# A hybrid attention layer on eight cores: a new order of the front, with the first tiles, the first weight chunk and the norm row's copy in halves

**Trace summary.** One profiled execution on the slowest core, in us unless ns is written; L12 is line 12 of the kernel. 1 busy time (PEld: TensorE's weight loads), 2 busy tenths in 40 slices (PEclk: granted clock), 3 DMA queues, 4 the chain that ended last, 5 costly groups with the idle time before them and its releaser, 6 DMA issues.

```text
span 317.5 us, 4861 instructions; the slowest of 8 cores (314.6 to 317.5 us)
## 1 busy us (share of the span) xinstructions
PE 304.0 (96%) x1823; PEld 267.6 (84%) x1823; DVE 222.5 (70%) x408; ACT 204.5 (64%) x342; POOL 42.9 (14%) x40
## 2 busy tenths in 40 slices
PE   8689999999999999999999999999999999998992
PEld 6589988889988888887899999889999888786771
DVE  2769971648978877988688837656813556887994
ACT  3669865645554554947683674888644377897752
POOL 2020510000000001000000063330033100446400
PEclk9899999999999999999999999999999999999997
DMA  7838684200212240412413251522306306999901
GB/s 177 286 91 312 219 233 166 66 3 0 86 49 68 66 159 22 132 68 79 148 51 123 73 194 67 200 67 68 117 17 199 132 2 180 279 291 310 309 23 68
DMA packets 16361, 41.26 MB, mean 130 GB/s; under 512 B 1665, under 2 KB 7969, under 8 KB 16210
## 3 DMA queue, kind: packets, MB, share of 16 engines
q1 hardware_dynamic: 14832, 37.03, 36.9%
q0 software_dynamic: 1008, 2.83, 2.9%
q10 hardware_dynamic: 498, 1.09, 1.1%
HBM read 40.42 MB, written 0.52 MB: 129 GB/s over the span
## 4 chain that ended last, share of the span: by engine, by line
PE 82%; DVE 7%; ACT 5%; DMA 2%; issue 2%; SPq 0%; ACTq 0%; DVEq 0%
PE ps L574 20%; PE ps L576 20%; PE ps L575 20%; PE ps L783 6%; PE ps L752 6%; PE ps L740 3%; PE ps L739 3%; DMA raw<-in_w_chunks 2%; PE ps L594 2%; DVE wl L1036 1%; ACT ka L879 1%; DVE kb L1056 1%; PE ps L697 1%; DVE pt L1249 1%; ACT prob L994 0%
## 5 line engine op out<-in xcount | busy, mean ns | idle before, releaser
L574 PE MATMUL ps<-wh,xh 128*128 128x256 f32 (+1 forms) x224 | 71.1, 317 | 3.0 <-DVE xl L1189 2.1
L575 PE MATMUL ps<-wl,xh 128*128 128x256 f32 (+1 forms) x224 | 69.5, 310 | 0.0
L576 PE MATMUL ps<-wh,xl 128*128 128x256 f32 (+1 forms) x224 | 69.5, 310 | 0.0
L848 ACT ACTIVATE wh<-raw 128x1024 fp32r<-128x1024 f32 x48 | 49.8, 1055 | 17.2 <-PE ps L576 13.0
L574 PE MATMUL ps<-xh,wh 128*128 128x512 f32 (+2 forms) x136 | 52.5, 386 | 0.1
L576 PE MATMUL ps<-xh,wl 128*128 128x512 f32 (+2 forms) x136 | 51.4, 378 | 0.0
L575 PE MATMUL ps<-xl,wh 128*128 128x512 f32 (+2 forms) x136 | 51.3, 377 | 0.0
L1036 DVE TENSOR_TENSOR wl<-raw,wh 128x1024 fp32r<-128x1024 f32 x39 | 48.5, 1249 | 3.2 <-ACT wh L848 3.1
L574 PEld LDWEIGHTS ps<-wh,xh 128*128 128x128 f32 x224 | 42.8, 191 | 5.9 <-DVE xl L1189 2.3
L576 PEld LDWEIGHTS ps<-wh,xl 128*128 128x128 f32 x224 | 42.7, 191 | 2.3
L575 PEld LDWEIGHTS ps<-wl,xh 128*128 128x128 f32 x224 | 42.8, 191 | 1.8
(11 more groups left out here) (214 smaller groups left out, 481.4 us busy)
## 6 DMA issues: line engine op xcount, KB each, us to landing
raw<-in_w_chunks SPq DMA_DIRECT2D x50, 512.0 KB, 4.1
xt<-in_x SPq DMA_DIRECT2D x8, 512.0 KB, 6.2
over_h<-in_w_chunks SPq DMA_DIRECT2D x6, 512.0 KB, 6.7
over_l<-in_w_chunks SPq DMA_DIRECT2D x6, 512.0 KB, 7.3
w<-in_w POOLq DMA_DIRECT2D x1, 1024.0 KB, 10.5
table<-in_tab_slc POOLq DMA_DIRECT2D x1, 512.0 KB, 3.8
table<-in_tab_dil ACTq DMA_DIRECT2D x1, 512.0 KB, 4.0
x_own<-in_x POOLq DMA_DIRECT2D x1, 512.0 KB, 4.2
```

What stands on the lines that cost most here:

```text
L574: nc.tensor.matmul(dst, lh, rh, start=first, stop=False, skip_group_check=True)
L575: nc.tensor.matmul(dst, lh, rl, start=False, stop=False, skip_group_check=True)
L576: return nc.tensor.matmul(dst, ll, rh, start=False, stop=last, skip_group_check=True)
L848: nc.scalar.activation(high, given, ACT.Copy).then_inc(s_wh, 1)
```

**Starting point.**

- time, median of 3 runs: 318.56 us
- time of the profiled execution: 319.22 us
- its span, slowest core (core 1): 317.5 us
- spans of the eight cores: 314.6 to 317.5 us
- TensorE busy: 304.0 us, 96%
- VectorE busy: 222.5 us, 70%
- ScalarE busy: 204.5 us, 64%
- granted TensorE clock of core 1, 10 to 15 us: 0.87
- the same, 15 to 20 us: 0.79
- longest waits of core 1's TensorE before 30 us: 2.1 us for the low part of the first tile, 1.1 for the first constant, 0.8 for the low part of the second tile
- ScalarE's wait for the first weight chunk, core 1: 2.09 us

**Task.**

```python
def rmsnorm(x, g):
    xf = x.astype(jnp.float32)
    y = xf * lax.rsqrt(jnp.mean(xf * xf, axis=-1, keepdims=True) + RMS_EPS)
    return (y * g.astype(jnp.float32)).astype(x.dtype)

def hybrid_layer(xn, w_in, ...):
    proj = jnp.einsum('bsd,dc->bsc', xn, w_in)       # xn: 1024 tokens x 1024, w_in: 1024 x 5912
    q_n, kv_n, g_n, z_n, qkv_d, z_d, mg = jnp.split(proj, offs, axis=-1)
    o_nsa = nsa_attention(q_n, kv_n, sigmoid(g_n), ...) * silu(z_n)
    o_dil = dilated_attention(qkv_d ...) * silu(z_d)
    merged = sigmoid(mg)[:, :, 0] * (o_nsa @ w_br_nsa) + sigmoid(mg)[:, :, 1] * (o_dil @ w_br_dil)
    return merged @ w_out

def reference(x, norm_g, ...):
    for layer in range(DEPTH):                       # DEPTH = 1
        xn = rmsnorm(h, norm_g[layer])
        h = h + hybrid_layer(xn, w_in[layer], ...)
    return rmsnorm(h, final_g)
```

**Change tried.** Nothing of the computation changes. The words of the front stand in a new order, with 38 F where there were 14 (F stands at the beginning as before, 7 of them ahead of GB; behind GB 31 instead of 7). ScalarE copies the norm row in two halves, right after the first sum of squares. The first weight chunk is split in two halves, and so are the normalization and the splitting of the first two token tiles (of the first only, before); the new word XU is the second half of a tile's split. The first loads wait for one another: the first chunk for an early memset of GpSimd, the next ones so that three are in flight behind the first tile.

```diff
 ORDER = """
-F F F NM0 F F F F GB Wl SQ0 F Wh F GC XT0 F F NM1 SQ1 F Wl F VN7:0 F Wh XT1 VN7:1 SQ2 NM2 NM3 SQ3 E VN3:0 XT2 E VN3:1 SQ4 NM4
+F F F NM0 F F F F GB SQ0 GC F F F F F F F F F F XT0 Wl F Wh XU0 F F F F F F F F F F F F SQ1 NM1 Wl VN7:0 F F F F F F F F Wh XT1 XU1 VN7:1 SQ2 NM2 NM3 SQ3 E VN3:0 XT2 E VN3:1 SQ4 NM4
...
+HALVED = 2
...
# SyncE
+                def landed(word):
                     n = int(word[1:])
+                    if word[0] == "w":
+                        return s_raw[RAW[n]], 16 * RAW[:n + 1].count(RAW[n])
+                    return s_x[n % 3], 16 * (n // 3 + 1)
+
+                for j, word in enumerate(LOADS):
+                    n = int(word[1:])
+                    if j == 1:
+                        sp.wait_ge(s_pad, 1)
+                    if 2 <= j <= 6:
+                        sp.wait_ge(*landed(LOADS[max(0, j - 3)]))
...
# TensorE, turn_tile(n)
-                        pe.wait_ge(s_xn_half, 1)
+                    if n < HALVED:
+                        pe.wait_ge(s_xn_half, n + 1)
...
-                        if n == 0 and k == KT // 2:
+                        if n < HALVED and k == KT // 2:
                             last.then_inc(s_turn_half, 1)
-                            pe.wait_ge(s_xn, 1)
+                            pe.wait_ge(s_xn, n + 1)
...
# TensorE, VN
+                        if c == 0 and t == OWN:
+                            pe.wait_ge(s_wl_half, 1)
+                        else:
+                            pe.wait_ge(*low_cut(c))
...
+                            if c == 0 and t == OWN and k == 2:
+                                pe.wait_ge(*low_cut(c))
...
# ScalarE, cut_high(c)
+                    if c == 0:
+                        nc.scalar.activation(high[:, 0:2, :], given[:, 0:2, :], ACT.Copy).then_inc(s_wh_half, 1)
+                        nc.scalar.activation(high[:, 2:4, :], given[:, 2:4, :], ACT.Copy).then_inc(s_wh, 1)
+                        return
...
# ScalarE, GC
+                        act.wait_ge(s_xn_half, 1)
+                        nc.scalar.activation(norm_gb[:, 0:HALF], ps[:, 4, :], ACT.Copy)
                         act.wait_ge(s_xn, 1)
-                        nc.scalar.activation(norm_gb[:, :], ps[:, 4:6, :].rearrange("p b c -> p (b c)"), ACT.Copy).then_inc(s_const, 1)
+                        nc.scalar.activation(norm_gb[:, HALF:D], ps[:, 5, :], ACT.Copy).then_inc(s_const, 1)
...
# ScalarE, XT and XU
+                        if n < HALVED:
+                            act.wait_ge(s_turn_half, n + 1)
+                            nc.scalar.activation(xh[:, 0:4, t * P:(t + 1) * P], ps[:, bank, :].rearrange("p (k t) -> p k t", t=P), ACT.Copy).then_inc(s_xh_half, 1)
                             continue
...
+                    elif step[0] == "XU":
+                        n = step[1]
+                        t, bank = TILE_ORDER[n], 3 + 2 * (n % 2)
+                        act.wait_ge(s_turn, n + 1)
+                        nc.scalar.activation(xh[:, 4:8, t * P:(t + 1) * P], ps[:, bank, :].rearrange("p (k t) -> p k t", t=P), ACT.Copy).then_inc(s_xh, 1)
...
# VectorE, normed(n); XT, XU and the first chunk's low part are in halves in the same way
+                    if n < HALVED:
+                        for b, done in ((0, s_xn_half), (1, s_xn)):
+                            cols = slice(b * HALF, (b + 1) * HALF)
+                            nc.vector.scalar_tensor_tensor(xn[n % 2][:, cols], xt[n % 3][:, cols], stat[:, 2, n:n + 1], norm_gb[:, cols],
+                                                           ALU.mult, ALU.mult).then_inc(done, 1)
+                        return
```

More of the change, by code:

```diff
@@ L389, in program @@
         s_wh, s_wl, s_used, s_unit, s_eh = (sem(n) for n in ("s_wh", "s_wl", "s_used", "s_unit", "s_eh"))
+        s_wh_half, s_wl_half = sem("s_wh_half"), sem("s_wl_half")
         s_free = [sem(f"s_free{b}") for b in range(NBANK)]
@@ L498, in load_chunk @@
                     sp.dma_start(loaded(c), w_chunks[c].rearrange("p (i c) -> p i c", c=QUARTER)).then_inc(s_raw[RAW[c]], 16)
-                for word in LOADS:
+                def landed(word):
                     n = int(word[1:])
+                    if word[0] == "w":
[7 more added lines that the diff above has]
+                        sp.wait_ge(*landed(LOADS[max(0, j - 3)]))
                     if word[0] == "w":
@@ L649, in dense @@
                         t = u[1]
-                        if t == OWN and part == 0:
-                            pe.wait_ge(s_xl_half, 1)
+                        n = TILE_ORDER.index(t)
+                        if n < HALVED and part == 0:
+                            pe.wait_ge(s_xl_half, n + 1)
                         else:
-                            pe.wait_ge(s_xl, TILE_ORDER.index(t) + 1)
+                            pe.wait_ge(s_xl, n + 1)
                         c = unit_chunk(u, part)
                         high, low = high_low(c)
-                        pe.wait_ge(*low_cut(c))
+                        if c == 0 and t == OWN:
+                            pe.wait_ge(s_wl_half, 1)
+                        else:
+                            pe.wait_ge(*low_cut(c))
                         rows = slice(t * P, (t + 1) * P)
                         for k in range(part * KT // 2, (part + 1) * KT // 2):
+                            if c == 0 and t == OWN and k == 2:
+                                pe.wait_ge(*low_cut(c))
                             cols = slice(k % 4 * 2 * P, (k % 4 + 1) * 2 * P)
@@ L1033, in cut_low @@
                 def cut_low(c):
+                    given, high, low = cut_operands(c)
+                    if c == 0:
+                        dve.wait_ge(s_wh_half, 1)
+                        nc.vector.tensor_tensor(low[:, 0:2, :], given[:, 0:2, :], high[:, 0:2, :].bitcast(f32), ALU.subtract).then_inc(s_wl_half, 1)
+                        dve.wait_ge(s_wh, 1)
+                        nc.vector.tensor_tensor(low[:, 2:4, :], given[:, 2:4, :], high[:, 2:4, :].bitcast(f32), ALU.subtract).then_inc(s_wl, 1)
+                        return
                     dve.wait_ge(s_wh, c + 1)
-                    given, high, low = cut_operands(c)
                     nc.vector.tensor_tensor(low, given, high.bitcast(f32), ALU.subtract).then_inc(s_wl, 1)
@@ L1185, in _ @@
                         t, bank = TILE_ORDER[n], 2 + 2 * (n % 2)
[L1186 to L1190, removed]
+                        if n < HALVED:
+                            dve.wait_ge(s_xh_half, n + 1)
+                            nc.vector.tensor_tensor(xl[:, 0:4, t * P:(t + 1) * P], ps[:, bank, :].rearrange("p (k t) -> p k t", t=P),
+                                                    xh[:, 0:4, t * P:(t + 1) * P].bitcast(f32), ALU.subtract).then_inc(s_xl_half, 1)
                             continue
@@ L1194, in _ @@
                                                 xh[:, :, t * P:(t + 1) * P].bitcast(f32), ALU.subtract).then_inc(s_xl, 1)
+                    elif step[0] == "XU":
+                        n = step[1]
+                        t, bank = TILE_ORDER[n], 3 + 2 * (n % 2)
+                        dve.wait_ge(s_xh, n + 1)
+                        nc.vector.tensor_tensor(xl[:, 4:8, t * P:(t + 1) * P], ps[:, bank, :].rearrange("p (k t) -> p k t", t=P),
+                                                xh[:, 4:8, t * P:(t + 1) * P].bitcast(f32), ALU.subtract).then_inc(s_xl, 1)
                     elif step[0] == "GW":
```

**After the run.** The kernel needs nearly the same time, 0.41% more.

The changed kernel takes 319.62 us (median of 6 runs, 319.37 to 319.89) against 318.44 us (317.88 to 319.16) for the kernel before beside it: a ratio of 1.0041, 95% interval 1.0021 to 1.0061. It is slower, by about 1.2 us, and its runs lie closer together (0.52 us between the fastest and the slowest, against 1.28).

What follows compares the result with a forecast made beforehand. TensorE, 96% busy, was taken as the bound, so delay of the third tile's transposes reaches the end nearly whole. The slowest core loses some 0.4 us, quick ones 1: 318.6 + 0.5 = 319.1 us, 8 in 10 between 317.5 and 320.3.

Steps and rivals of the forecast that it cites:

- TensorE's queue is in order, so fillers delay ready work: TensorE's front: 24 added filler matmuls, 0.22 us each, run in order ahead of the first and second tiles' transposes.
- The sum up to the third tile: Front, core 1: fillers from 7.28, second tile's transposes near 16.7, third's sum of squares 18.2 to 18.4, transposes about 21.3 us.
- The evenness: Core 1's front: the 2.09 us wait for the first weight chunk and the 0.79 clock from 15 to 20 us go.
- What the quick cores lose: Front of quick cores, from core 4: third tile's transposes near 20 us instead of 18.98, a loss of 1 us.
- The step from the slowest core to the time: The slowest core sets the time and loses only some 0.4 us; 318.6 + 0.5 gives 319.1 us.
- the likeliest outcome by the chances: Whole kernel time within 0.3% of before, chance 0.43; slower by over 0.3% had 0.35, faster 0.22.
- That the first tile comes earlier: Front: the earlier first tile, with the early norm row copy and the halves, gains about 1 us ahead of the fillers.
- The gain of about 1 us that the queue hides: Front: earlier first tile, early norm row copy and halves all gain about 1 us, but the queue of fillers hides it.
- The strongest way to the other side: Fillers cheaper than summed, full clock everywhere: slowest core falls from 317.5 to 315.4 us, time 317.3; faster by over 0.3%: 0.22.

**Why the prediction was right in its mechanism, and what it sized wrong.**

The change made the kernel slower because it put 24 filler matmuls into TensorE's queue, a good part of them ahead of work that was ready. The proof is in three runs. The fillers alone, added to the kernel before, took it to 319.97 us (ratio 1.0048, 1.0032 to 1.0063), as far as the whole change did (319.62 us; 1.0041, 1.0021 to 1.0061). The changed kernel with the old number of fillers took 317.68 us (ratio 0.9973, 0.9952 to 0.9994), 1.9 us less than with the new. And the changed kernel with seven fillers less, ahead of the second tile's transposes, took 318.37 us: these seven were worth 1.2 us of time and 1.56 us of the third tile's start.

**TensorE's queue is in order, so fillers delay ready work: right.** On the slowest core of the changed kernel the first tile was normalized at 8.46 us and transposed from 9.74, the second at 15.50 and transposed from 16.73, each behind a row of fillers. By the Trainium skill, "TensorE: Matmul & The Clock Gate", section "Architectural detail: the array is 16× 32×32, not 1× 128×128", TensorE's queue can draw a weight load ahead of running matmuls, while ScalarE and VectorE are strict. The trace agrees for TensorE: the weight load of the first transpose starts at 9.63 us, when the last filler still runs, 0.11 us ahead of the transpose; the transposes themselves overtook no filler.

**The sum up to the third tile: right in size, and to 0.1 us by some luck.** For a late core the forecast had the second tile's transposes near 16.7, the third tile's sum of squares at 18.2 to 18.4 and its transposes at about 21.3 us. They came at 16.73, 18.34 and 21.39 on core 7. But the sum began at 7.28 us, when the fillers behind the norm row's broadcast had started on core 1 of the kernel before; on core 7 they started at 7.51, and the way from there to the second tile's transposes took 9.22 us instead of the 9.4 summed, so that two small errors cancel. For a quick core the forecast had 17.1 for the sum of squares and near 20 for the transposes; core 4 had 17.10 and 20.15. A filler was taken as 0.22 us; ten of them, from 7.51 us to the start of the transposes at 9.74, make 0.22 each.

**The evenness (the wait for the first weight chunk and the lower clock go): right as far as it went.** The wait is gone. The granted clock from 10 to 20 us is 1.00 on all cores; before, it had been lower only on core 1, with 0.87 and 0.79. The spans of the cores lie within 1.5 us instead of 2.9 in the profiled executions; the median over the six executions of the changed kernel is 1.6 us, over 43 of the kernel before 2.2. Evenness of the clock did not need so many fillers in the front: with the old number the granted clock from 10 to 20 us was 1.00 on all cores of the profiled execution too.

**What the quick cores lose: too small.** It was put at 1 us, from core 4. The quickest span rose by 2.0 us: core 7 of the kernel before, which began to split its first weight chunk at 6.69 us, had its third tile's transposes at 17.87, and with the new queue no core had them before 19.90. This step did not set the time, as another core is slowest.

**The step from the slowest core to the time: the mis-sized term.** The forecast let the slowest core lose about 0.4 us and added 0.5 to the median, 318.6, for 319.1 us; measured are 1.2 us of time. The 0.4 was worked out on core 1 of the profiled execution, which took 319.22 us and is not typical. That core had the lower clock for a stretch, and its third tile's transposes started 11.85 us after the split of the first weight chunk, against 10.97 on six other cores: an estimated 0.9 us from the clock, which the change wins back only where it was lost. Without it the core's span of 317.5 us would be 316.6 by that estimate, and 316.6 is also the median of the slowest spans over 43 other executions of the kernel before; only in 13 of them was the slowest core one with a mean clock of 0.990 or less. The changed kernel's slowest span has a median of 318.1 us. So the slowest core typically lost about 1.5 us of span, not 0.4. No trace of a typical execution exists, so that its loss lies in the front is inferred, from the way behind the third tile's transposes, which takes nearly the same in both kernels (296.4 to 296.9 us before; 296.7 to 296.9 on six cores after, 297.5 and 297.8 on two). The time of 319.62 us is inside the range given, but the likeliest outcome by the chances, within 0.3%, did not come: it was slower by 0.41%.

**That the first tile comes earlier: no effect.** The first tile's sum of squares starts at 4.05 to 5.41 us over the cores where the other loads wait for it, and at 4.27 to 5.55 in the kernel before. Taking the waits among the loads out changed nothing with all the fillers (319.66 against 319.62 us), and nothing with the old number of fillers (a ratio of 0.9969 to the kernel before without the waits, 0.9973 with them).

**The gain of about 1 us that the queue hides: right, and it is there to be had.** With the old number of fillers the new order and the halves give 0.27% to 0.31%, 0.9 to 1.0 us under the kernel before. The traces show how the pace changes. In the kernel before, ScalarE was idle for 0.65 to 2.48 us for the first weight chunk on every core, and the third tile's transposes followed its split by 10.97 us on six of them. With the new order, the old number of fillers and no waits among the loads, ScalarE waits for that chunk on no core, and on seven of the eight cores the third tile's transposes follow the first tile's sum of squares by 13.05 or 13.06 us instead. How much of the gain is the order and how much the halves was not tried. Under the full queue a little of it is left: the whole change takes 0.3 us less than the fillers alone.

**The strongest way to the other side** was that fillers are cheaper than summed and that the full clock brings every core to 315.4 us. The fillers cost what was summed, and the clock was full; it was not enough, as the queue held every core back. What a kept clock is worth is only suggested: of the 43 executions of the kernel before, the 13 whose slowest core had a mean clock of 0.990 or less have a median of 319.1 us, the other 30 one of 318.3. With the old number of fillers in the changed kernel, the three executions with such a core (317.98 to 318.75 us) are 0.6 to 1.7 us above the quickest four (317.04 to 317.37), but one of 319.08 us had none. Without the waits among the loads as well, none of ten executions had such a core, so that clock can be kept without the added fillers.

**What to carry to other kernels.**

A filler that keeps TensorE's clock is free only while nothing behind it in the queue is ready. The 24 added ones hold the queue for some 5.3 us (an estimate, 0.22 us each) and cost 1.2 us of time in the kernel before (319.97 us against 318.7 beside it) and 1.9 us in the changed one; the seven that stood wholly ahead of ready work cost their full price in the third tile's start. So compare where the work's data are ready with where the work starts. When fillers and a real shortening of a chain come together, time the shortening with the old fillers first; here the same edit was worth -0.3% without the added ones and +0.4% with them. When the time is that of the slowest of several cores, ask how typical the profiled slow core is before its loss is added to the median: here it had lost 0.9 us to something that most executions did not have.

**What the runs showed that had not been expected.**

TensorE's pace doubled at very different moments, which the start of the fillers behind the norm row's broadcast shows. The four records of the broadcast matmul start at 4.18 to 4.58 us on every core of every run; they took 3.39 us on core 7 of the changed kernel, whose first filler behind them started at 7.51, and 1.88 us on core 2 of the kernel before:

```profile
4.21 1.88 PE L796 MATMUL ps<-table,mix_nsa 128*128 128x512 f32 x4
5.93 0.61 PE L791 MATMUL ps<-mix_nsa 128*128 128x128 f32 x4
```

Over all runs that first filler started anywhere from 5.90 to 7.51 us, though TensorE had done the same work up to there. A record of filler takes some 0.22 us from 1.13 to 4.28 us and 0.11 behind the broadcast; this ratio of two is that of the two levels of the clock, 1.2 and 2.4 GHz, although the granted clock of the stretches reads 1.00 there throughout. By the Trainium skill, "TensorE: Matmul & The Clock Gate", section "What's actually happening", the array starts throttled and activity releases it; the rows' durations agree, the granted clock of the first stretch does not show it. In the profiled execution of the changed kernel this moment decides which core is slowest: on six of the eight cores the span follows the end of the broadcast (6.01 us and 316.6 on core 6, 7.51 us and 318.1 on core 7). Cores 4 and 5 (6.27 and 6.40 us, 317.9 and 317.8) lost some 0.6 to 1.1 us more behind the third tile; on core 4, 0.70 us of it is a wait of TensorE for VectorE at 281 us that the others do not have, and on core 5 the cause stays open.

With the order and the halves but few fillers and no waits among the loads, the arrival of the first tile moves into that place: on seven of the eight cores the third tile's transposes start 13.05 or 13.06 us after the first tile's sum of squares, which starts at 4.23 to 5.58 us. On core 0, where the fillers behind the broadcast start last (7.38 us), it takes 13.82 us.
